# HGRN recurrence: the sample's tiles first, output products and RWKV norm items moved into the prompt's steps

## The chip, the cores and the metric

The kernel is one launch on one core of a Trainium2 chip. The metric is the device time of the launch in microseconds. Everything is fp32.

## What is computed

One encoder layer over two batches with shared weights: a prompt of 1024 tokens and a sample of 512. Each goes through the whole layer alone.

```python
h = _rms_norm(x, norm1_w)
u = einsum('btd,dc->btc', h, w_in)              # D_MODEL 1024
y_a = _rwkv7_mixer(u_r, ...)                    # 8 heads x 64, both directions
y_b = _hgrn2_mixer(u, lb, hgrn_gnorm_w)         # 4 heads x 128, both directions
x = x + einsum('btc,cd->btd', concat([y_a, y_b]), w_out)
h2 = _rms_norm(x, norm2_w)
x = x + _hier_moe(h2, ...)                      # top 1 of 4 groups, top 2 of 8 experts
return _rms_norm(x, final_norm_w)
```

The end of the RWKV mixer works per head: the sum of both directions, minus its mean, over its root mean square, times `lnx_w` plus `lnx_b`, plus a bonus, times a gate. The HGRN mixer is a recurrence in chunks of 32 tokens:

```python
o = A @ v + (q * exp(G)) @ S                    # A: masked q k^T inside the chunk
S = exp(G_last) * S + (k * exp(G_last - G))^T @ v
...
o = o[0] + flip(o[1])                           # sum of the two directions
o = o * rsqrt(mean(o * o) + eps) * gnorm_w * silu(gate)
```

## The kernel before

The program is a chain of blocks with a barrier between them: RWKV projection; RWKV recurrence with the HGRN projection beside it; then the block of this change, `mix_hgrn_project_out`; then the last routing, the experts, and the final norm. The block of this change takes the HGRN recurrence, both norms, the output projection, the second norm and the router.

Tokens are in 12 tiles of 128 (`TILES`): 0 to 7 are the prompt (`TILES_P` = 8), 8 to 11 the sample. The recurrence has 12 **steps** c, one per tile, and in each both directions: direction 0 writes tile c, direction 1 its mirror image, `mirror(c)` (7 - c in the prompt, 19 - c in the sample). So a tile is finished when both it and its mirror image have been a step: tiles 3 and 4 in step 4, 0 and 7 in step 7, 9 and 10 in step 10, 8 and 11 in step 11. `FINISHED` is the list of tiles in that order. The state is set to zero where the sample begins.

A step on TensorE is: `scores` (the masked q k^T of one tile for all 8 heads and directions, `ps_s`), and for each direction `turn_k` (4 transposes of k into `ps_k`), `out` (8 products into `ps_o`), `grow` (4 products k^T v into `ps_k`). VectorE does `prep` (four scalings of k and q of a tile), the mask, and in `grow` the state's update; `out` is copied by ScalarE or, for the second direction that reaches a tile, added by VectorE. The loop runs one tile ahead: pass c issues the scores of c + 1.

Everything else is **filler** for the gaps of the recurrence:

- 12 RWKV norm items (`ITEMS`, 4 pairs of heads x 3 spans of 512 tokens): `r_sum` (GpSimd adds the directions), `r_mean` (TensorE averages within a head into bank `ps_x`, VectorE subtracts), `n_sq` (ScalarE squares), `n_ss` (TensorE sums squares into `ps_y`; VectorE and ScalarE make the root), `n_inv`, `n_wide` (VectorE inverts, ScalarE spreads, TensorE transposes into `ps_x`, VectorE scales, shifts and gates: three operations).
- 12 HGRN norm items, one per finished tile: `n_sq`, `n_ss`, `n_inv`, `n_wide`, with two operations of VectorE at the end.
- per finished tile n (in the order of `FINISHED`) the output products `half` (four pieces of four products with a moving side of 512 columns, into `ps_out`), `x1` (VectorE adds the residual), `msq` and `h2n` (second norm), `turn` (transposes of h2 into `ps_x`), `routed` (router product into `ps_y`), and per pair of tiles `choose`, `weigh`, `rank`, `place`.

The order is written by two functions that every engine's program replays. `fillers()` makes the list of filler pieces, each with a cost in rough TensorE microseconds and the step from which it may run. `schedule()` runs the steps and, at four places (**gaps**) in each, `gap(c, budget)` takes pieces from the head of the list until the budget is spent or the head isn't ready:

```python
def gap(c, budget):
    while rest and budget > 0 and rest[0][3] <= c:
        name, args, cost, _ = rest.pop(0)
        run(name, *args)
        budget -= cost
```

The list begins with the 12 RWKV items; then come HGRN item 0 and, for each n, tile n's products with HGRN item n + 1 and the second norm of tile n - 1 between them. The budget of a gap is 2.0 up to step 4 and 6.0 from there. What is left after step 11 is issued as one tail. A single bank `ps_x` serves `r_mean`, `n_wide` and `turn` one after the other, and each use waits until the one before has been read.

SyncE issues all loads in the same order: k and q of a tile two steps ahead (`load_kq`, 1 MB), v (`load_v`), y of an item two items ahead (`load_y`), gates two norm items ahead (`load_g`, which waits until the item two back has been gated), one of the eight rows of `w_out` with each of the items 0 to 7, then the clearing of the slots, the small weights and three x tiles with items 8 to 10.

## Time and profile before

| | us |
|---|---|
| median of 3 runs | 2493.8 (2487.49 to 2498.68) |
| profiled execution, time | 2501.38 |
| profiled execution, span | 2499.8 |
| TensorE matmul busy | 2314.5 (93%) |
| VectorE busy | 1007.3 (40%) |
| ScalarE busy | 707.9 (28%) |
| GpSimd busy | 394.6 (16%) |
| mean granted TensorE clock | 0.95 |

The profile is one execution, with each engine's instructions in time. PE is TensorE, DVE VectorE, ACT ScalarE, POOL GpSimd, SP SyncE; `L2024` is line 2024 of the kernel. An fp32 matmul appears as two instructions, so x8 are four matmuls. PEclk is the clock that TensorE was granted, as a share of 2.4 GHz; it is either 1.2 or 2.4 GHz at a time. The chain of work that ended last lies in the final norm and says nothing on this block; the block is read from TensorE's timeline between 1281 and 1726 us.

### The profile page before, as it was taken

To read this page: it belongs to the slowest core of one execution; us is meant where nothing else is said; L and a number is where in the kernel's file an instruction comes from. 1 tells how busy PE (TensorE), PEld (TensorE's weight loads), DVE (VectorE), ACT (ScalarE), POOL (GpSimd) and SP (SyncE) were. 2 spreads that over 40 slices of the span, in tenths; PEclk is the share of its full clock that TensorE was granted. 3 is DMA by queue.
4 is the path that set the end of the run, shared out by engine and by line. 5 is a ranking of instruction groups with operands and counts; after the bars stand their busy time and mean duration, and the time that the engine had idled before them with its cause. 6 is when DMAs were issued, how large, how long until landed. Compare 5 with 4: busy or idle time off the path is not lost. (4 is left out here: it accounts for less than half of the span.)

```text
span 2499.8 us, 64602 instructions
## 1 busy us (share of the span) xinstructions
PE 2314.5 (93%) x28038; PEld 1523.8 (61%) x28038; DVE 1007.3 (40%) x2154; ACT 707.9 (28%) x1398; POOL 394.6 (16%) x503
## 2 busy tenths in 40 slices
PE   7989999979999999999978899997799999999991
PEld 4444444436656666556547756764688888888880
DVE  3236666723553654635636534444111111111113
ACT  4124454613453544434612112221000000000002
POOL 0002222200000000000011000001433333333330
PEclk9989999989999999999977899998899999999995
DMA  4113334353243343432357433232799999999976
GB/s 133 34 47 119 122 126 140 127 125 96 66 113 100 90 109 76 111 98 63 102 186 253 138 93 109 90 137 91 285 347 360 334 357 337 356 342 354 340 259 231
DMA packets 351916, 437.01 MB, mean 175 GB/s; under 512 B 164528, under 2 KB 283456, under 8 KB 343488
## 3 DMA queue, kind: packets, MB, share of 16 engines
q1 hardware_dynamic: 335168, 397.94, 47.0%
q0 software_dynamic: 14400, 35.57, 5.6%
q8 instruction: 190, 3.11, 0.5%
q10 hardware_dynamic: 2112, 0.01, 0.1%
q14 instruction: 46, 0.38, 0.0%
HBM read 329.87 MB, written 103.45 MB: 173 GB/s over the span
## 5 line engine op out<-in xcount | busy, mean ns | idle before, releaser
L1124 PE MATMUL m_ps_pp<-hT,r_wcol 128*128 128x512 f32 x864 | 430.9, 623 | 15.3 <-PEq L350 15.1
L491 PE MATMUL r_pp<-hT,r_wcol 128*128 128x512 f32 x720 | 313.3, 595 | 1.5 <-DVE hT L742 1.3
L2554 PE MATMUL e_ps_g<-e_xT,e_wg 128*128 128x128 f32 x2048 | 236.1, 276 | 16.1 <-DVE e_xT L2610 16.1
L2554 PEld LDWEIGHTS e_ps_g<-e_xT,e_wg 128*128 128x128 f32 x2048 | 233.3, 193 | 16.6 <-DVE e_xT L2610 16.6
L2554 PEld LDWEIGHTS e_ps_u<-e_xT,e_wu 128*128 128x128 f32 x2048 | 233.6, 192 | 14.8 <-issue 14.8
L491 PEld LDWEIGHTS r_pp<-hT,r_wcol 128*128 128x128 f32 x720 | 136.6, 192 | 168.2 <-issue 165.9
L1124 PEld LDWEIGHTS m_ps_pp<-hT,r_wcol 128*128 128x128 f32 x864 | 149.0, 191 | 146.7 <-issue 135.7
L2554 PE MATMUL e_ps_u<-e_xT,e_wu 128*128 128x128 f32 x2048 | 233.8, 275 | 0.0
L2563 PE MATMUL e_ps_y<-e_wd,e_hid 128*128 128x512 f32 x512 | 225.1, 592 | 1.1 <-issue 1.1
L2049 PE MATMUL o_ps_out<-o_wout,y 128*128 128x512 f32 x384 | 179.8, 613 | 5.1 <-DVE y L2255 5.1
L2617 DVE TENSOR_SCALAR e_y<-e_ps_y,e_row 128x512 f32<-128x512 f32 x32 | 24.0, 750 | 342.0 <-PE e_ps_y L2563 342.0
L2563 PEld LDWEIGHTS e_ps_y<-e_wd,e_hid 128*128 128x128 f32 x512 | 94.8, 190 | 108.5 <-issue 108.5
L2441 POOL DMA_INDIRECT e_x<-h,e_idx x140 | 136.9, 978 | 60.8 <-issue 31.4
L2595 ACT ACTIVATE e_silu<-e_ps_g 128x512 f32<-128x512 f32 x32 | 19.1, 597 | 423.4 <-PE e_ps_g L2554 423.4
L2049 PEld LDWEIGHTS o_ps_out<-o_wout,y 128*128 128x128 f32 x384 | 72.2, 198 | 79.4 <-issue 79.4
L1832 POOL MEMSET g_mask<- 128x256 f32 x1 | 0.3, 311 | 758.7 <-POOLq L993 758.7
L1300 ACT ACTIVATE m_v<-m_ps_x 32x256 f32<-32x256 f32 x192 | 71.9, 374 | 169.8 <-PE m_ps_x L1184 168.1
L2539 POOL DMA_INDIRECT total<-e_y,e_row x32 | 54.8, 1713 | 317.2 <-DVE e_y L2617 285.6
L724 POOL TENSOR_TENSOR r_spans<-r_spans 128x512 f32<-128x512 f32 x24 | 39.0, 1641 | 409.5 <-DVE r_spans L813 408.4
L2624 DVE TENSOR_TENSOR e_hid<-e_ps_u,e_silu 128x512 f32<-128x512 f32 x32 | 22.1, 692 | 201.6 <-PE e_ps_u L2554 201.6
L2610 DVE STREAM_TRANSPOSE e_xT<-e_x 128x1024 f32<-128x1024 f32 x33 | 67.1, 2034 | 42.5 <-DMA e_x<-h,e_idx 29.3
L1610 POOL DMA_INDIRECT slots<-q_token,dest x24 | 24.9, 1040 | 352.5 <-issue 179.3
(344 smaller groups left out, 3336.5 us busy)
## 6 DMA issues: line engine op xcount, KB each, us to landing
e_wg<-in_moe_w_gate_dram SPq DMA_DIRECT2D x32, 2048.0 KB, 13.1
e_wu<-in_moe_w_up_dram SPq DMA_DIRECT2D x32, 2048.0 KB, 14.5
e_wd<-in_moe_w_down_dram SPq DMA_DIRECT2D x32, 2048.0 KB
r_wcol<-in_w_in_dram SPq DMA_DIRECT2D x35, 512.0 KB, 5.5
ar<-r_ar SPq DMA_DIRECT2D x24, 512.0 KB, 2.7
kb<-r_kb SPq DMA_DIRECT2D x24, 512.0 KB, 2.8
m_ar<-ar SPq DMA_DIRECT2D x48, 256.0 KB, 4.6
m_kb<-kb SPq DMA_DIRECT2D x48, 256.0 KB, 3.5
```

Source lines behind the costliest of these rows:

```text
L491: last = nc.tensor.matmul(pp[k % SPANS][:], wcol[q][:, c], self.hT[:, c, s * SPAN:(s + 1) * SPAN], start=c == 0, stop=c == KT - 1)
L724: nc.gpsimd.tensor_tensor(gx[d][:], gi[d][:], sg[d][:], ALU.subtract).then_inc(*pool_aux.inc(f"gx{d}"))
L1124: last = nc.tensor.matmul(pp[n % 2][:], wcol[(k + 2) % 3][:, c], self.hT[:, c, span(s)], start=c == 0, stop=c == KT - 1)
L1300: last = nc.scalar.activation(out, ps_ru[quad[q]], ACT.Copy)
L1610: self.nc.gpsimd.indirect_dma_start(self.slots, bass.IndirectOffsetOnAxis(ap=self.dest[k][:, t:t + 1], axis=0), self.token[k][:, t], None) ...
L2049: last = nc.tensor.matmul(ps_out[:, h * SPAN:(h + 1) * SPAN], y[:, k, tile(FINISHED[n])], wout[:, k, h * SPAN:(h + 1) * SPAN], start=k == ...
L2441: self.nc.gpsimd.indirect_dma_start(self.e_x[u][:, g], None, self.h2.rearrange("t (q e) -> (t q) e", q=4), bass.IndirectOffsetOnAxis(ap=se ...
L2539: nc.gpsimd.indirect_dma_start(self.total, bass.IndirectOffsetOnAxis(ap=row[u][:, 0:1], axis=0), y[u][:], None, compute_op=ALU.add).then_i ...
L2554: last = nc.tensor.matmul(ps[:, q * P:(q + 1) * P], w[u][:, c, q * P:(q + 1) * P], xT[u][:, c * P:(c + 1) * P], start=c == 0, stop=c == KT ...
L2563: last = nc.tensor.matmul(ps_y[:, n * 512:(n + 1) * 512], hid[u][:, q * P:(q + 1) * P], wd[u][:, q, n * 512:(n + 1) * 512], start=q == 0, ...
L2610: nc.vector.transpose(xT[u][:].rearrange("p (c g j) -> p g c j", g=4, j=CH), x[u][:].rearrange("p g (i c) -> p g c i", c=KT)).then_inc(*dv ...
L2617: return nc.vector.tensor_scalar(y[u][:, 512:], ps_y[:, 512:], gate[u], None, ALU.mult)
```

## The change

`STREAM` gives the order in which the steps take the tiles: the sample's 8 to 11 in steps 0 to 3, then the prompt's 0 to 7 in steps 4 to 11. `FINISHED` follows it: 9, 10 (step 2), 8, 11 (step 3), 3, 4 (step 8), 2, 5, 1, 6, 0, 7 (step 11). The state is zeroed before tile 0 instead of before tile 8. The RWKV items take the sample's span first (items 0 to 3). `norms` is the new common order of the 24 norm items: RWKV items 0 to 3, HGRN item 0, and then, for each of the four sample tiles, the next HGRN item and two of the remaining eight RWKV items. The budgets change, and SyncE's loads of small things are moved to the four early items.

```diff
+STREAM = [*range(TILES_P, TILES), *range(TILES_P)]
+FINISHED = [t for c in STREAM for t in sorted({c, mirror(c)}) if max(t, mirror(t)) == c]
...
+            OF_S = PAIRS * (SPANS - SPANS_P)
+            TILES_S = TILES - TILES_P
+            norms = [("r", k) for k in range(OF_S)] + [("h", 0)]
+            for n in range(TILES_S):
+                norms += [("h", n + 1)] * (n + 1 < TILES_S) + [("r", OF_S + 2 * n), ("r", OF_S + 2 * n + 1)]
+            norms += [("h", n) for n in range(TILES_S, TILES)]
...
                 for n in range(TILES + 1):
-                    norm("n_sq", n + 1)
+                    first, last = (("r", OF_S + 2 * n), ("r", OF_S + 2 * n + 1)) if n < TILES_S else (("", 0), ("", 0))
+                    early = ("h", n + 1) if n + 1 != TILES_S else ("", 0)
+                    if n == TILES_S:
+                        norm("n_wide", "r", ITEMS - 1)
+                        for name in ("n_sq", "n_ss", "n_inv", "n_wide"):
+                            norm(name, "h", n)
+                    norm("n_sq", *early)
+                    norm("r_sum", *first)
+                    if 0 < n < TILES_S:
+                        norm("n_wide", "r", OF_S + 2 * n - 1)
                     late("h2n", n - 1, 0)
                     late("half", n, 3.5, 0, 0)
-                    norm("n_ss", n + 1, 0.9)
+                    norm("n_ss", *early)
+                    norm("r_mean", *first)
+                    norm("n_sq", *first)
...
-                    budget = 2.0 if c < TILES_P // 2 + 1 else 6.0
+                    budget = 2.0 if c < TILES_S // 2 + 1 else 5.0
...
-                        if k < KY:
-                            sp.dma_start(wout[:, k], a["w_out"][0, k * P:(k + 1) * P]).then_inc(wout_loaded, 16)
-                        elif k == KY:
+                        if k < KY // 2:
+                            for c in range(2 * k, 2 * k + 2):
+                                sp.dma_start(wout[:, c], a["w_out"][0, c * P:(c + 1) * P]).then_inc(wout_loaded, 16)
+                        elif k == KY // 2 + 1:
...
-                        elif k == KY + 1:
+                        if k == KY // 2 - 1:
...
-                                self.waits(eng, (wout_loaded, 16 * KY), dve_r.at("gated", ITEMS - 1))
+                                self.waits(eng, (wout_loaded, 16 * KY), dve_r.at("gated", OF_S - 1))
+                            if n == TILES_S:
+                                self.waits(eng, dve_r.at("gated", ITEMS - 1))
...
-                    nc.vector.memset(decay[:, :, SEQ_P // CH:SEQ_P // CH + 1], 0.0).then_inc(cleared, 1)
+                    nc.vector.memset(decay[:, :, 0:1], 0.0).then_inc(cleared, 1)
```

Where the steps indexed a tile by c, they now index it by `STREAM[c]`. The instructions themselves keep their number and shapes; their order changes. (The lines of the changed kernel lie about 30 further down.)

TensorE, third and fourth gap of step 0, before. The last `out` product, then `r_mean` (`o_ps_x<-y,headsum`), `n_ss` (`o_ps_y`), `n_wide` (`ident,o_wide`), `grow` (`o_ps_k<-e_wu,e_wg`) and the three again:

```order
L2019 MATMUL o_ps_o<-e_wu,e_wg 128x128
L2024 MATMUL o_ps_x<-y,headsum 128x512
L2032 MATMUL o_ps_y<-headsum,o_sq 128x2 x4
L2039 MATMUL o_ps_x<-ident,o_wide 128x128 x4
L2008 MATMUL o_ps_k<-e_wu,e_wg 128x128 x4
```

The same place after, up to the scores of step 1:

```order
L2047 MATMUL o_ps_o<-e_wd,e_wu 128x128
L2048 MATMUL o_ps_o<-e_wu,e_wg 128x128
L2068 MATMUL o_ps_x<-ident,o_wide 128x128 x4
L2037 MATMUL o_ps_k<-e_wu,e_wg 128x128 x4
L2015 MATMUL o_ps_s<-e_wg 32x32 x3
```

The two mean and two variance products are gone from here, and the fourth gap is empty.

TensorE, second half of step 4 after, from the last `out` product of direction 1: `r_mean` of an RWKV item, `turn` (`o_ps_x<-ident,o_x`), a `half` (`o_ps_out`), `grow`, `n_wide`, `n_ss`, the router product, the next `n_wide`, and the first `half` of the next tile:

```order
L2048 MATMUL o_ps_o<-e_wu,e_wg 128x128
L2053 MATMUL o_ps_x<-y,headsum 128x512
L2089 MATMUL o_ps_x<-ident,o_x 128x128 x4
L2080 MATMUL o_ps_out<-o_wout,y 128x512 x4
L2037 MATMUL o_ps_k<-e_wu,e_wg 128x128 x4
L2068 MATMUL o_ps_x<-ident,o_wide 128x128 x4
L2061 MATMUL o_ps_y<-headsum,o_sq 128x2 x4
L2096 MATMUL o_ps_y<-o_wr,o_h2T 128x36 x8
L2068 MATMUL o_ps_x<-ident,o_wide 128x128 x4
L2080 MATMUL o_ps_out<-o_wout,y 128x512 x4
```

In the corresponding rows of before (step 6) no RWKV item stands between the products:

```order
L2019 MATMUL o_ps_o<-e_wu,e_wg 128x128
L2008 MATMUL o_ps_k<-e_wu,e_wg 128x128 x4
L2065 MATMUL o_ps_y<-o_wr,o_h2T 128x36 x8
L2049 MATMUL o_ps_out<-o_wout,y 128x512 x4
L2032 MATMUL o_ps_y<-allsum,o_sq 128x1 x4
L2001 MATMUL o_ps_k<-ident,e_wd 128x128 x4
```

TensorE, end of step 8 after, where the first prompt tile is finished (`grow`, `n_ss`, `n_wide`, the first `half` of that tile, scores):

```order
L2037 MATMUL o_ps_k<-e_wu,e_wg 128x128 x4
L2061 MATMUL o_ps_y<-allsum,o_sq 128x1 x4
L2068 MATMUL o_ps_x<-ident,o_wide 128x128 x4
L2080 MATMUL o_ps_out<-o_wout,y 128x512 x4
L2015 MATMUL o_ps_s<-e_wg 32x32 x3
```

Before, at the end of step 10, where the first sample tile is finished, halves of an earlier tile and a `turn` lie between the same three:

```order
L2008 MATMUL o_ps_k<-e_wu,e_wg 128x128 x4
L2049 MATMUL o_ps_out<-o_wout,y 128x512 x4
L2032 MATMUL o_ps_y<-allsum,o_sq 128x1 x4
L2058 MATMUL o_ps_x<-ident,o_x 128x128 x4
L2049 MATMUL o_ps_out<-o_wout,y 128x512 x4
L2039 MATMUL o_ps_x<-ident,o_wide 128x128 x4
```

Here the halves that stood between the norm's products are gone: the sample's are used up two steps earlier.

## Rows read from the trace of the kernel before

**Rows 1.** By stretch: length, busy (count) by engine, then PEclk, DMA share, GB/s.

```profile
1290.20:1314.70 24.50, 20.95 (x149) 16.86 (x149) 11.74 (x20) 5.82 (x10) 6.17 (x5) 0.57 0.93 291
1314.70:1344.80 30.10, 26.38 (x212) 22.83 (x212) 19.56 (x39) 7.50 (x16) 3.85 (x3) 0.73 0.71 233
1344.80:1372.15 27.35, 23.42 (x210) 20.35 (x209) 20.07 (x37) 7.79 (x17) 5.68 (x4) 0.81 0.90 295
1372.15:1388.66 16.51, 15.38 (x184) 14.41 (x184) 12.19 (x23) 4.93 (x10) 0.00 (x0) 0.94 0.78 246
1388.66:1400.77 12.11, 10.72 (x153) 10.22 (x153) 9.29 (x17) 2.39 (x4) 0.00 (x0) 1.00 0.52 155
1400.77:1420.44 19.67, 14.19 (x165) 13.48 (x164) 9.68 (x22) 2.66 (x5) 0.00 (x0) 0.87 0.38 108
1420.44:1725.50 305.06, 291.55 (x1742) 191.59 (x1740) 124.33 (x363) 63.88 (x121) 17.17 (x16) 0.95 0.34 108
sum 435.30, PE 402.60 PEld 289.74 DVE 206.86 ACT 94.96 POOL 32.87; mean PE 57.51 PEld 41.39 DVE 29.55 ACT 13.57 POOL 4.70
```

**Rows 2.** TensorE's timeline, step 0: start, length, instruction, [idle before].

```profile
1327.86 1.02 PE L2024 MATMUL o_ps_x<-y,headsum 128*128 128x512 f32 x2
...
1329.93 0.63 PE L2039 MATMUL o_ps_x<-ident,o_wide 128*128 128x128 f32 x4 [0.26 <-DVE y L2217]
1330.39 0.60 PE L2001 MATMUL o_ps_k<-ident,e_wd 128*128 128x128 f32 x4
...
1332.62 1.02 PE L2024 MATMUL o_ps_x<-y,headsum 128*128 128x512 f32 x2
...
1337.88 1.09 PE L2039 MATMUL o_ps_x<-ident,o_wide 128*128 128x128 f32 x4 [3.46 <-DVE y L2217]
...
1340.47 1.91 PE L2024 MATMUL o_ps_x<-y,headsum 128*128 128x512 f32 x2
```

**Rows 3.** VectorE's timeline, step 0.

```profile
1328.06 1.12 DVE L2198 SCALAR_TENSOR_TENSOR e_wg<-e_wg,g_upto,o_ps_k 128x128 f32<-128x128 f32 x4 [1.54 <-PE o_ps_k L2008]
...
1335.92 1.21 DVE L2181 TENSOR_TENSOR e_wu<-e_wg,g_upto 128x1024 f32<-128x1024 f32 x1
1337.06 0.68 DVE L2217 SCALAR_TENSOR_TENSOR y<-o_ps_x,y 128x512 f32<-128x512 f32 x1
```

**Rows 4.** TensorE's timeline, steps 3 and 10.

```profile
1397.50 0.66 PE L2001 MATMUL o_ps_k<-ident,e_wd 128*128 128x128 f32 x4 [1.22 <-DVE e_wg L2198]
...
1629.52 0.66 PE L2001 MATMUL o_ps_k<-ident,e_wd 128*128 128x128 f32 x4 [1.22 <-DVE e_wg L2198]
```

**Rows 5.** Instructions on tile y (min/median/max ns), RWKV norm items.

```profile
L2237 DVE SCALAR_TENSOR_TENSOR y<-y,o_lnw,o_ps_x x12: 706/744/749, 1313.1 to 1389.6; 128x512 f32<-128x512 f32 x12
L2240 DVE SCALAR_TENSOR_TENSOR y<-y,o_lnb,o_bv x12: 752/752/753, 1313.9 to 1390.4; 128x512 f32<-128x512 f32 x12
L2243 DVE TENSOR_TENSOR y<-y,o_gt x12: 691/691/1641, 1314.7 to 1391.2; 128x512 f32<-128x512 f32 x12
```

**Rows 6.** VectorE's timeline, end of step 4.

```profile
1418.24 0.16 DVE L2223 TENSOR_SCALAR o_var<-o_ps_y 128x4 f32<-128x4 f32 x1
```

**Rows 7.** TensorE's timeline, from the end of step 4.

```profile
1414.86 1.05 PE L2032 MATMUL o_ps_y<-allsum,o_sq 128*128 128x1 f32 x8 [0.61 <-ACT o_sq L2102]
1419.56 1.11 PE L2039 MATMUL o_ps_x<-ident,o_wide 128*128 128x128 f32 x4 [3.65 <-ACT o_wide L2112]
...
1427.74 1.09 PE L2001 MATMUL o_ps_k<-ident,e_wd 128*128 128x128 f32 x4
1428.62 5.41 PE L2049 MATMUL o_ps_out<-o_wout,y 128*128 128x512 f32 x8
```

**Rows 8.** Groups by line: busy, mean ns, idle before.

```profile
L2049 PE MATMUL o_ps_out<-o_wout,y 128*128 128x512 f32 x384 | 179.8, 613 | 5.1 <-DVE y L2255 5.1
L2065 PE MATMUL o_ps_y<-o_wr,o_h2T 128*128 128x36 f32 x192 | 24.2, 285 | 0.7 <-ACT o_h2T L2127 0.7
```

**Rows 9.** Who waited for whom, TensorE, 1440 to 1650.

```profile
PE o_ps_out L2049 <- DVE y L2255: 5.1, 2, 4.3
```

More of the change, by code:

```diff
@@ L1698, in mix_hgrn_project_out @@
             FILLED = 1 + 2 * NC + 2 * (NC - 1)
-            is_r = lambda k: k < ITEMS
+            OF_S = PAIRS * (SPANS - SPANS_P)
[4 more added lines that the diff above has]
+            norms += [("h", n) for n in range(TILES_S, TILES)]
+            nth = {item: k for k, item in enumerate(norms)}
+            is_r = lambda k: norms[k][0] == "r"
+            g_bytes = lambda k: sum(32 if is_r(i) else 16 for i in range(k % RING_G, k + 1, RING_G))
+            r_span = lambda k: (SPANS_P + k // PAIRS) % SPANS
+            step_at = STREAM.index
             span = lambda s: slice(s * SPAN, (s + 1) * SPAN)
@@ L1753, in fillers @@
                         route("place", n - 1)
-                    norm("n_inv", n + 1)
+                    norm("n_inv", *early)
                     late("half", n, 3.5, 0, 1)
-                    norm("n_wide", n + 1, 1.1)
+                    norm("n_wide", *early)
+                    norm("n_ss", *first)
+                    norm("r_sum", *last)
                     route("choose", n, 1)
                     late("half", n, 3.5, 1, 0)
+                    norm("n_inv", *first)
+                    norm("r_mean", *last)
+                    norm("n_sq", *last)
                     route("choose", n, 2)
@@ L1763, in fillers @@
                     late("half", n, 3.5, 1, 1)
+                    norm("n_wide", *first)
+                    norm("n_ss", *last)
+                    norm("n_inv", *last)
                     late("x1", n, 0)
@@ L1856, in r_sum @@
                     def r_sum(k):
-                        u, rows = k % RING_B, split(y[:, k % PAIRS, span(k // PAIRS)])
+                        u, rows = k % RING_B, split(y[:, k % PAIRS, span(r_span(k))])
                         self.waits(pool, (y_loaded[u], 32 * (k // RING_B + 1)))
@@ L1894, in load_g @@
                         else:
-                            t = FINISHED[k - ITEMS]
-                            back = k - RING_G
-                            self.waits(sp, dve_r.at("gated", back) if is_r(back) else dve_h.at("gated", back - ITEMS))
+                            t = FINISHED[norms[k][1]]
                             sp.dma_start(by_k(gt[u][:]), self.hgate[:, :, tile(t)].rearrange("j p t -> p j t")
@@ L2023, in r_mean @@
                         self.waits(eng, pool_sum.at("sum", k), bank_x.free(("mean", k)))
-                        nc.tensor.matmul(ps_x[:], self.headsum[:], y[:, k % PAIRS, span(k // PAIRS)], start=True, stop=True
+                        nc.tensor.matmul(ps_x[:], self.headsum[:], y[:, k % PAIRS, span(r_span(k))], start=True, stop=True
                                          ).then_inc(bank_x.made, 1)
@@ L2214, in r_mean @@
                     def r_mean(k):
-                        rows = y[:, k % PAIRS, span(k // PAIRS)]
+                        rows = y[:, k % PAIRS, span(r_span(k))]
                         self.waits(eng, bank_x.full(("mean", k)))
```

81 lines of the change are left out of this document (40 added, 41 removed).

## Prediction

> **What bounds the kernel now.** I read the page's slices first, then TensorE's timeline of the stage that the change touches, cut at the first score matmul of each recurrence step. Step c is the pass c of the loop; it begins with the scores of tile c + 1, so step 0 begins at 1314.70 us. The dense part of the stage runs from 1290.2 to 1725.5, and in these 435.3 us TensorE is busy for 402.6 [rows 1]. It is the bound in every stretch, but not evenly: in steps 0 and 1 (30.10 and 27.35 us) the granted clock is 0.73 and 0.81 and nearly 4 us each are idle, while step 3, which has no filler, takes 12.11 us at clock 1.00 with 10.72 busy. Steps 5 to 11 and the tail behind the recurrence are one row, 305.06 us with 291.55 busy at 0.95: the output products fill them.
>
> The change removes no matmul. So a gain can only come from idle time and from low clock, and I account for both by place. A gap is one of the four places of a step where filler is issued.
>
> **What steps 0 to 2 give back.** Before, they carry most of the RWKV norm items 3 to 11. After it only what is left of items 2 and 3 lies there, and steps 1 and 2 run without filler. Step 0 loses these pieces. In its second gap, the mean product of an item, some 0.9 us (1.02 by its row, a part of it beside the next). In its third, a mean product, a variance product and a wait: from 1332.62 to 1337.88 is 5.26 us, of which 3.46 is a wait for VectorE's mean subtraction, which stands behind the four scalings of the next tile (the last of them 1.21 us, the subtraction begins at 1337.06) [rows 2, 3]. The transpose and the state product behind that wait took 1340.47 - 1337.88 = 2.59 us; the transpose's row says 1.09 where the one at 1329.93 says 0.63, so they ran at the lower clock, and half, 1.3, falls away with the wait. The fourth gap goes whole, 1340.47 to 1344.80, 4.3 us. That is 11.8 of 30.1, and 18.3 us are left. Step 1 becomes what step 3 is now: 12.11 instead of 27.35. Step 2 becomes what step 4 is now: 19.67 us (no filler, then the norm of the first finished HGRN tile) instead of 16.51. Before, steps 3 and 4 come on top ahead of the first output product. So up to it there were 30.10 + 27.35 + 16.51 + 12.11 + 19.67 = 105.7 us, and 18.3 + 12.1 + 19.7 = 50.1 come in their place: **55.6 less**.
>
> Something of this goes to SyncE's queue. The w_out rows now come two to an item, and all eight, the small weights and three x tiles are issued within four items, that is by the first gap of step 0; in the stretch ahead of step 0 the DMA engines are at 0.93 with 291 GB/s already [rows 1]. The gates of item 3 and the prompt items' first loads are queued behind this. I charge 2.4 us (bounds 0, if VectorE gets the gates in time as now, and 7, for 2 MB more ahead of them at those 291 GB/s). **53.2 less.**
>
> **What the later part gains in length.** (a) Two more steps lie in it. At full clock a step is 10.72 us of matmuls [rows 1]. A step without filler also has a wait of 1.2 us for the state's update, seen in step 3 and again in step 10, where the filler had run out [rows 4]. By the order, before has steps 3, 4 and 10 without filler, after has 1, 2, 7 and 8: the sample's tiles are used up with step 6, and the first prompt tiles are finished only in step 8. 2 x 10.72 + 1.6 = **23.0 more**.
>
> (b) Eight items. From the mean product at 1327.86 over the variance product and the transpose to 1330.39 are 2.53 us, 0.26 of them a wait [rows 2]: 2.27 each, **18.2 more**. VectorE's and ScalarE's part of an item lies beside the products.
>
> (c) Waits around these items. In steps 4 to 6 the mean product is directly followed by transposes of h2, which want the same bank; it is free once VectorE has subtracted the mean. In a first gap that is 0.69 and the way there and back, 0.9 us idle, three times; in a third gap VectorE has the last scaling ahead (1.21, of which the mean product covers 0.9), 1.3 us idle, twice. At a step's end, the variance product of an item is followed by that same item's transpose: between the two VectorE has the state update, 1.12 us, and the three operations of the earlier item, 0.74 + 0.75 + 0.69 [rows 3, 5], and from the variance operation to the transpose are another 1419.56 - 1418.24 = 1.3 [rows 6, 7]; with two ways of 0.2 it makes 5.0. Covered are 3.0, by the earlier item's transpose (0.46), the variance product (0.8) and the router product (24.2 / 12 = 2.0 by its group, 1.7 at full clock) [rows 8]. That leaves 2.0, in steps 4 and 5. In step 3 no router product lies there, 3.7 are idle, but the wait of 4.3 for the first residual sum [rows 9] runs beside it and comes no second time. 2.7 + 2.6 + 4.0 = **9.3 more** (bounds: 3, if VectorE is mostly ahead, by the wait of 0.26 on the same bank [rows 2]; 18, if each wait costs as much again in clock).
>
> (d) A second uncovered chain. At the end of step 8 the order puts the variance product, the transpose and the first output product of tile 3 directly behind each other. Before, this happens once, in step 4; in step 10 the output halves of tile 7 lie between. Its price is read in step 4: 0.61 us wait for the square and 3.65 for the spread roots [rows 7]. Where there the scores follow, the output product now waits until VectorE has gated the tile, two operations (0.74 and 0.69 by the like ones of an item [rows 5]) and a way of 0.3: 1.7. Idle 6.0. Behind it the matmuls run at the lower clock: the scores took 7.30 us (1420.44 to 1427.74), the transposes 0.88, half of which is clock, 4.1, and eight product instructions 5.41 [rows 7] against 8 x 179.8 / 384 = 3.7 by their group [rows 8]: 5.8. Together **11.8 more** (bounds 0, if the chain is as hidden as in step 10 of before, and 14).
>
> **Sum**: -53.2 + 23.0 + 18.2 + 9.3 + 11.8 = **+9.1 us**. The profiled execution has a span of 2499.8 and a time of 2501.4; it would come to 2510.5. The median of the three runs is 2493.8, 7.6 below the profiled one, and the forecast stands there: 2502.9 us. The rest of the program (RWKV ahead, routing and experts behind) keeps its instructions, and the first expert's weights, issued at the recurrence's end, come some 20 us of product work earlier; nothing waited for them.
>
> **A page against a row.** In step 0 the clock is 0.73 over 30.10 us [rows 1]. The Trainium skill, "TensorE: Matmul & The Clock Gate", section "Terms", puts the loss at the throttled time times (1 - K/N), which at half rate is half of it. An estimate by that page: 0.27 / 0.5 of 30.10 is 16.3 us throttled, 8.1 lost, idle time counted with it. By my rows it is 26.38 busy less 19.8 for a step and four items, 6.6. By the page the front gives back 1.5 more, and the sum would be +7.6.
>
> **The rivals.** *Slower: the clock falls in the steps without filler.* For it: step 4 runs at 0.87, and step 1 will follow a step 0 that is slow for half of its time. Against it: step 3 ran at 1.00 behind the same waits. If steps 1, 7 and 8 ran at three quarters, each would have 14.3 us of matmuls instead of 10.7: 3 x 3.6 = 10.8 more, 2514; with the upper bounds of (c) and of the queue (8.7 and 4.6), 2527. It decides against "no change" once a tenth of these steps' 32 us of work is slow (3.4 us more make the +12.5). The Trainium skill, same page, section "HAM oscillation — how this bites in real kernels", describes such a pattern: bursts with a wait ahead of each start slow again every time.
>
> *Faster: the chains cost little.* The products hide the waits of (c) to their lower bound, and the chain of step 8 is hidden: -55.6 + 23.0 + 18.2 + 3 + 0 = -11.4, 2482; if the 13 us of idle that steps 5 to 11 show (305.06 - 291.55) shrink by a quarter too, 2479. For it: VectorE is busy for only 124 of 305 us there. Against it: the chain in step 4 was as bare as this one, and VectorE was idle there too.
>
> *The change doesn't do what it says:* a prompt item is late (its loads pass SyncE behind gate, x and h2 waits) and holds back the products. Its loads are issued two items ahead, at least 10 us; it would cost 10 to 20 us, and belongs to the slower side.
>
> **How the numbers follow.** Forecast (savings and costs cancel to within 12 us): 0.5. Slower, by clock or late loads: 0.36. Faster, by hidden chains: 0.14. About 0.5% (12.5 us) is what a measurement can tell from no change, so same 0.5, slower 0.36, faster 0.14. The range reaches to 2479 below, and to 2521 above, between the clock's 2514 and 2527.
>
> **What would show it.** Step 0 near 18 us and step 1 near 12; the first output product some 53 us earlier; no filler in steps 7 and 8 and, at the end of step 8, 6 us idle on TensorE ahead of the output product; waits of 1 to 2 us ahead of h2 and item transposes in steps 4 to 6; the dense part's end near 1735. The prediction is wrong if steps 1, 7 and 8 show a clock well below 1, or if steps 3 to 6 show none of these waits.

## The result and the profile after

| | before, us | after, us |
|---|---|---|
| median, first comparison (7 runs each) | 2494.19 | 2508.41 (2498.26 to 2520.64) |
| median, second comparison (31 and 12 runs) | 2496.69 | 2509.52 (2498.11 to 2513.93) |
| profiled execution, time | 2501.38 | 2519.91, and 2513.09 in a second profile (e9_again) |

The ratio is 1.0062 (95% interval 1.0032 to 1.0092) in the first comparison and 1.0040 (1.0022 to 1.0058) in the second, 13 to 14 us by the medians. The forecast was 9.1 us more, ratio 1.0036. The change costs about half a per cent: both intervals lie above 1, and the bound of 0.5% that the prediction set for "same" lies between the two values. Two executions are outliers and are left out of the ratios: one of 3914 us among the 31 here and one of 5914 us in e6_items_apart.

The profile after, cut at the first score matmul of each pass (columns as in [rows 1]). The rows are the stretch ahead of step 0, then steps 0 to 9 one by one, then steps 10 and 11 with the tail:

```profile
1291.00:1315.46 24.46, 19.76 (x146) 16.22 (x146) 11.68 (x20) 5.82 (x10) 5.63 (x5) 0.64 1.07 350
1315.46:1332.22 16.76, 15.53 (x184) 14.56 (x183) 12.75 (x25) 4.47 (x9) 2.34 (x2) 0.93 0.82 243
1332.22:1351.41 19.19, 12.16 (x153) 11.66 (x153) 9.29 (x17) 2.39 (x4) 0.00 (x0) 0.82 0.65 216
1351.41:1371.24 19.83, 14.36 (x165) 13.48 (x164) 9.69 (x22) 2.66 (x5) 0.00 (x0) 0.86 0.39 107
1371.24:1415.01 43.77, 40.40 (x234) 27.04 (x233) 19.87 (x37) 7.24 (x15) 2.54 (x2) 0.83 0.46 134
1415.01:1456.85 41.84, 37.47 (x250) 25.45 (x249) 17.18 (x34) 9.10 (x18) 2.53 (x2) 0.88 0.43 138
1456.85:1501.52 44.67, 40.29 (x250) 27.85 (x249) 17.08 (x34) 8.58 (x17) 2.54 (x2) 0.81 0.40 126
1501.52:1538.31 36.79, 33.80 (x233) 24.53 (x233) 17.64 (x61) 10.51 (x19) 0.00 (x0) 0.83 0.32 105
1538.31:1552.30 13.99, 12.77 (x154) 12.38 (x153) 7.64 (x16) 2.39 (x4) 4.08 (x4) 0.83 0.38 96
1552.30:1578.32 26.02, 18.94 (x174) 14.23 (x173) 12.48 (x26) 3.18 (x6) 0.00 (x0) 0.80 0.37 112
1578.32:1609.32 31.00, 31.00 (x233) 21.96 (x232) 12.94 (x28) 5.06 (x11) 0.00 (x0) 0.94 0.22 70
1609.32:1743.53 134.21, 133.35 (x641) 80.69 (x640) 57.12 (x206) 34.04 (x64) 13.06 (x12) 1.00 0.36 124
sum 452.53, PE 409.82 PEld 290.05 DVE 205.35 ACT 95.44 POOL 32.72; mean PE 34.15 PEld 24.17 DVE 17.11 ACT 7.95 POOL 2.73
```

Read it against [rows 1] in three pieces. **The front** (steps 0 to 2, up to the first output product) takes 1371.24 - 1315.46 = 55.8 us, where steps 0 to 4 took 105.7: 50 us given back. **The rest** takes 1743.53 - 1371.24 = 372.3 instead of 305.1: 67 us more. Begin and first stretch add 0.8. That is the 18 us between the two profiled executions. The stage from 1291.00 on is 17.2 us longer than before's (452.53 against 435.30). Of the same matmuls TensorE is busy 7.2 us longer (409.82 against 402.60): that part is clock. The other 10.0 are idle, 42.7 us against 32.7.

TensorE's timeline has the waits: in step 1, at the end of step 3, ahead of the h2 transposes of step 4 (those of step 5 wait as long), ahead of the router product at the end of step 4, and three in the chain at the end of step 8. The mean product at 1420.28 is there for its length, which the section on e2_apart takes up:

```profile
1342.15 1.12 PE L2030 MATMUL o_ps_k<-ident,e_wd 128*128 128x128 f32 x4 [5.81 <-DVE e_wg L2230]
...
1409.18 0.66 PE L2068 MATMUL o_ps_x<-ident,o_wide 128*128 128x128 f32 x4 [3.38 <-ACT o_wide L2144]
...
1420.28 2.06 PE L2053 MATMUL o_ps_x<-y,headsum 128*128 128x512 f32 x2
1423.21 1.08 PE L2089 MATMUL o_ps_x<-ident,o_x 128*128 128x128 f32 x4 [0.88 <-DVE y L2249]
...
1438.69 1.02 PE L2053 MATMUL o_ps_x<-y,headsum 128*128 128x512 f32 x2
1440.93 0.63 PE L2089 MATMUL o_ps_x<-ident,o_x 128*128 128x128 f32 x4 [1.22 <-DVE y L2249]
...
1449.39 2.15 PE L2096 MATMUL o_ps_y<-o_wr,o_h2T 128*128 128x36 f32 x16 [2.28 <-issue]
...
1564.75 1.05 PE L2061 MATMUL o_ps_y<-allsum,o_sq 128*128 128x1 f32 x8 [0.61 <-ACT o_sq L2134]
1569.45 1.11 PE L2068 MATMUL o_ps_x<-ident,o_wide 128*128 128x128 f32 x4 [3.65 <-ACT o_wide L2144]
1572.18 6.21 PE L2080 MATMUL o_ps_out<-o_wout,y 128*128 128x512 f32 x8 [1.61 <-issue]
```

The wait of 5.81 in step 1 is VectorE's: its timeline shows it waiting for the gates of item 3, and SyncE's queue shows why these are late. They are issued behind the router's weights and three loads of x.

```profile
1339.59 0.75 DVE L2272 SCALAR_TENSOR_TENSOR y<-y,o_lnb,o_bv 128x512 f32<-128x512 f32 x1 [5.68 <-DMA o_gt<-rgate]
```

```profile
1325.99 2.09 SPq L1996 DMA_DIRECT2D o_wr<-in_router_expert_w_dram  x1
1328.12 3.85 SPq L1935 DMA_DIRECT2D o_x<-in_x_sample_dram  x3
1332.02 1.63 SPq L1923 DMA_DIRECT2D o_bv<-bonusv  x1
1333.69 0.43 SPq L1924 DMA_DIRECT2D o_gt<-rgate  x1
```

**How far one profile carries.** The second profile of the same kernel (e9_again) has the same idle in every step from 2 on, to 0.01 us, but another clock. Its steps 3 to 6 as one row, its steps 8 and 9, and its sum:

```profile
1371.78:1534.21 162.43, 147.30 (x962) 102.02 (x961) 71.79 (x166) 35.43 (x69) 7.61 (x6) 0.87 0.42 130
```

```profile
1546.76:1572.08 25.32, 18.23 (x174) 14.01 (x173) 12.49 (x26) 3.18 (x6) 0.00 (x0) 0.87 0.38 115
1572.08:1603.06 30.98, 30.98 (x233) 22.39 (x233) 12.94 (x28) 5.07 (x11) 0.00 (x0) 0.94 0.22 71
...
sum 445.43, PE 406.34 PEld 288.15 DVE 205.41 ACT 95.55 POOL 32.66; mean PE 33.86 PEld 24.01 DVE 17.12 ACT 7.96 POOL 2.72
```

Steps 3 to 6 took 162.4 us here and 167.1 in the first profile. So a stretch of one profile can be read for idle to a tenth of a us, but for clock only to some 5 us; where a verdict hangs on clock I go by the ratios. In this second profile the front (1316.19 to 1371.78) gives back 105.7 - 55.6 = 50.1, and the rest (to 1737.27) costs 365.5 - 305.1 = 60.4.

### The profile page after: what moved, and what is told of

Read it like the earlier page. It is cut to its first block and busy times, and to the rows that moved or that the text cites. A ratio compares the mean times of both kernels' runs of the same rounds, so it can differ in the third digit from the quotient of the medians.

```text
span 2518.3 us, 64603 instructions
## 1 busy us (share of the span) xinstructions
PE 2324.1 (92%) x28038; PEld 1526.7 (61%) x28038; DVE 1005.0 (40%) x2154; ACT 707.9 (28%) x1398; POOL 393.9 (16%) x503
## 5 line engine op out<-in xcount | busy, mean ns | idle before, releaser
L492 PEld LDWEIGHTS r_pp<-hT,r_wcol 128*128 128x128 f32 x720 | 138.0, 194 | 169.6 <-issue 167.1
L2080 PE MATMUL o_ps_out<-o_wout,y 128*128 128x512 f32 x384 | 187.9, 636 | 1.6 <-issue 1.6
L2622 ACT ACTIVATE e_y<-e_ps_y,e_row 128x512 f32<-128x512 f32 x32 | 22.0, 687 | 205.9 <-PE e_ps_y L2594 205.9
```

Source lines behind the costliest of these rows:

```text
L492: last = nc.tensor.matmul(pp[k % SPANS][:], wcol[q][:, c], self.hT[:, c, s * SPAN:(s + 1) * SPAN], start=c == 0, stop=c == KT - 1)
L2080: last = nc.tensor.matmul(ps_out[:, h * SPAN:(h + 1) * SPAN], y[:, k, tile(FINISHED[n])], wout[:, k, h * SPAN:(h + 1) * SPAN], start=k == ...
```

## Experiments

My theory after the result: the loss lies in the RWKV pieces between the output products and in the chain of step 8, each wait costing as much again in clock. The rivals: it lies in the order of tiles alone, in the late gates, or in the bare steps. (A bare step has no filler.)

**e1_tiles_only: the order of tiles without the move of items.** All 12 RWKV items stay at the head, and the rows of `w_out` are loaded one to an item again. The budget of 5.0 stays. (The main lines of the edit.)

```diff
-            OF_S = PAIRS * (SPANS - SPANS_P)
+            OF_S = ITEMS
...
-                norms += [("h", n + 1)] * (n + 1 < TILES_S) + [("r", OF_S + 2 * n), ("r", OF_S + 2 * n + 1)]
+                norms += [("h", n + 1)] * (n + 1 < TILES_S)
...
```

> One part of the change alone: the sample's tiles come first, but all 12 RWKV norm items stay at the head of the filler, with the w_out rows one to an item as before. Theory (the costs add up by place): steps 0 to 2 take about 30 + 27 + 24 us instead of 16.8 + 19.2 + 19.8 of the changed kernel, the waits ahead of the h2 and item transposes in steps 3 to 6 (9.7 us) and the wait for the gates in step 1 (5.7) are gone, the eight items' 18 us leave the later part, and one more step is without filler. The chain without cover at the end of step 8 (5.9 idle, some 5 in clock) stays. Stage 10 to 13 us longer than the kernel before, time ratio 1.004 to 1.005. Rival (the loss lies in the items between the products): the stage is as long as before, within 3 us.

Measured: 2488.16 against 2491.49, ratio 0.9994 (0.9974 to 1.0014). I expected a loss and there is none. The new order of tiles together with its budget of 5.0 costs nothing; the half per cent comes with the move of the items and of the `w_out` rows. What the order costs by itself is not shown: e11_before_thin below gains 0.3% in the old order by a smaller budget alone, so the order may cost something that the budget paid. The old order with a budget of 5.0 was not run.

**e2_apart: the pieces of the first four tiles' filler apart.** An output half (or, where there is none, a variance product) between a mean product and the h2 transposes, and between the variance product and the transpose of one item; the residual sum right behind the last half. From the fifth tile on the h2 transposes stay where they were.

```diff
+                    late("h2n", n - 1, 0)
+                    late("half", n, 3.5, 0, 0)
                     if 0 < n < TILES_S:
                         norm("n_wide", "r", OF_S + 2 * n - 1)
-                    late("h2n", n - 1, 0)
-                    late("half", n, 3.5, 0, 0)
...
-                    late("turn", n - 1, 1.1, 0)
+                    if n >= TILES_S:
+                        late("turn", n - 1, 1.1, 0)
...
                     late("half", n, 3.5, 0, 1)
+                    if n < TILES_S:
+                        late("turn", n - 1, 1.1, 0)
+                    norm("n_ss", *first)
                     norm("n_wide", *early)
-                    norm("n_ss", *first)
...
-                    late("turn", n - 1, 1.1, 1)
+                    if n >= TILES_S:
+                        late("turn", n - 1, 1.1, 1)
                     late("half", n, 3.5, 1, 1)
+                    late("x1", n, 0)
+                    if n < TILES_S:
+                        late("turn", n - 1, 1.1, 1)
+                    norm("n_ss", *last)
                     norm("n_wide", *first)
-                    norm("n_ss", *last)
                     norm("n_inv", *last)
-                    late("x1", n, 0)
```

> Changed kernel, with filler pieces of the first four tiles put in another order: an output half, and where there is none a variance product, now stands between an item's mean product and the h2 transposes and between an item's variance product and its transpose; the residual sum comes right behind the last half. Theory: the waits of 3 x 0.88 and 2 x 1.22 ahead of the h2 transposes and of 3.38 + 2.28 + 2.28 at the steps' ends shrink to under 3 us together, and the clock drops behind them go with them: the stage 8 to 14 us shorter than the changed kernel, ratio to before about 1.002. Rival (VectorE is simply behind there): the waits move to other places and the stage is within 3 us of the changed kernel's.

Measured: 2486.47, ratio 0.9980 (0.9961 to 0.9999): the whole loss is gone, and more than I expected. **e5_turns_apart** moves the two `turn` lines alone (the h2 transposes), **e6_items_apart** makes the other moves.

> The changed kernel with one edit of e2_apart alone: in the sample's tiles the h2 transposes stand behind the next output half, no longer between it and a mean product; the items' variance products and transposes stay where the changed kernel has them. Theory (each wait costs itself and as much again in clock): the five waits of 0.9 and 1.2 us ahead of the h2 transposes go (5.1 us idle), and with the clock 10 to 12 us: ratio to the kernel before 1.002, about half of what e2_apart gained over the changed kernel. Rival (the clock stays low as long as any of the waits is left): only the 5 us of idle go, clock of steps 3 to 5 still 0.81 to 0.88, ratio 1.004. Second rival: it is all in these waits, ratio 0.998 as in e2_apart.

> The changed kernel with the other edit of e2_apart alone: the variance product of an item stands ahead of the transpose of the one before it, an output half or the residual sum between an item's own two; the h2 transposes stay right behind the mean products. Theory: the 3.4 and 2.3 us waits at the step ends go in part, the 0.9 and 1.2 us waits ahead of the h2 transposes stay; idle of steps 3 to 5 falls from 12.1 to about 8, and 8 to 10 us are saved with the clock, ratio 1.002 to 1.003. Rival (clock stays low): 4 us, ratio 1.0045. If the one edit and the other together give less than e2_apart's 20 us, the two kinds of wait hold the clock down jointly.

Measured: e5 1.0034 (1.0019 to 1.0049), e6 1.0020 (1.0003 to 1.0037). Steps 3 to 6 as one row, of e5, of e6 and of e2:

```profile
1367.94:1526.19 158.25, 146.00 (x961) 101.64 (x960) 71.88 (x166) 35.55 (x69) 7.62 (x6) 0.88 0.44 134
```

```profile
1363.40:1516.86 153.46, 141.19 (x962) 97.37 (x961) 70.59 (x163) 34.77 (x69) 7.59 (x6) 0.91 0.44 136
```

```profile
1368.31:1512.99 144.68, 138.84 (x962) 98.74 (x961) 71.95 (x166) 34.73 (x69) 7.63 (x6) 0.91 0.47 146
```

Idle is length less the first busy number: 15.1 us in the changed kernel, 12.3 with either edit, 5.8 with both. Each edit alone takes away 2.9 us, together 9.3. With one edit the other kind of wait stays and small new ones appear: e5 waits 3.38 and 2.21 us at the ends of steps 3 and 4 and twice 0.78 ahead of a norm's transpose, e6 keeps 0.88 and 1.22 ahead of the h2 transposes and has 1.16 ahead of an output half. Against e9_again, length falls by 162.4 - 144.7 = 17.8 us for 9.3 us of idle. The remaining 8.5 are busy time of the same 962 instructions, so clock. Against the first profile length falls by 22.4 us. By the ratios, 0.6 to 0.8% of the whole, e2_apart is worth 15 to 20 us.

So the order of the pieces is worth about twice the idle that it takes away. That each wait costs as much again in clock, as my theory had it, is not shown. The busy time falls by 1.3 us with e5, 6.1 with e6 and 8.5 with both, though e5 and e6 take away equal idle; differences of this size also lie between two profiles of one kernel. And in the timeline above the mean product at 1420.28 takes 2.06 us where the one at 1438.69 takes 1.02: the clock was at 1.2 GHz before the wait of 0.88 at 1423.21, with no wait since 1409.18, behind the scores, four transposes and the variance product (0.50 from 1421 to 1427). After the wait of 1.22 at 1440.93 it stayed at 2.4 GHz until behind the router product (1.00 from 1428 to 1450). What lowered it at 1420 was not tried.

**e3_held: the first prompt tile's norm inside the last sample tile's products,** so that the chain of step 8 lies behind halves.

```diff
-                norms += [("h", n + 1)] * (n + 1 < TILES_S) + [("r", OF_S + 2 * n), ("r", OF_S + 2 * n + 1)]
+                norms += [("h", n + 1)] + [("r", OF_S + 2 * n), ("r", OF_S + 2 * n + 1)]
...
-                    early = ("h", n + 1) if n + 1 != TILES_S else ("", 0)
+                    early = ("h", n + 1)
...
```

> Changed kernel, but the norm of the first prompt tile stands in the filler ahead of the last sample tile's products and the last two RWKV items, which so are held back until step 8, as the halves of tile 7 were in the kernel before. Theory: the chain at the end of step 8 (0.61 + 3.65 + 1.61 idle, and the lower clock behind it) is covered, 10 to 12 us less; one or two more steps are without filler (1.2 wait each, and the clock may fall there), 2 to 4 more: stage 6 to 10 shorter than the changed kernel's, ratio about 1.003. Rival (clock falls in steps without filler): steps 6 to 8 show a clock under 0.9 and the stage is as long as the changed kernel's or longer.

Measured: 2507.47, ratio 1.0075 (1.0052 to 1.0098), no gain. The chain is gone from step 8 (1.2 us idle instead of 7.1), but the held-back item now stands in step 9 with its own waits, 3.9 and 2.3 us, and step 9 is 7.4 us idle:

```profile
1558.29 0.63 PE L2085 MATMUL o_ps_x<-ident,o_x 128*128 128x128 f32 x4 [3.94 <-DVE y L2245]
...
1568.45 2.82 PE L2092 MATMUL o_ps_y<-o_wr,o_h2T 128*128 128x36 f32 x16 [2.29 <-issue]
```

The wait was moved, not covered. The rival's sign is there too: steps 6 and 7, without filler, ran at 0.69 and 0.87, step 8 at 1.00, and the stage took 446.1 us, as long as the changed kernel's 445.4 in e9_again. How much of the missing gain is the moved wait and how much the clock of the bare steps, one profile doesn't separate.

**e4_later_x: the three x loads an item later in SyncE's queue.**

```diff
+                        if k == KY // 2:
                             for n in range(RING_X):
                                 load_x(n)
```

> Changed kernel, with SyncE's three loads of x moved from the fourth to the fifth RWKV item, out of the way of the gates of item 3. Theory: these gates are issued 3.9 us earlier and have 1.5 MB less ahead of them, so VectorE's wait of 5.68 and TensorE's of 5.81 in step 1 shrink to 0 to 2 us, and the lower clock behind them goes: the stage 5 to 8 us shorter, ratio about 1.003 to 1.004. Rival (the bandwidth, not the order, is short): the wait stays above 4.

Measured: 2502.94, ratio 1.0057 (1.0034 to 1.0079). Step 1 is 3.0 us idle instead of 7.0 or 4.8 in the two profiles of the changed kernel, yet the ratio shows no gain. The late gates are real: in the profiles with the x loads in their old place (after, e9_again, e2_apart, e7_warm, e10_thin) step 1 idles 4.8 to 8.4 us, in those with the later place (e4_later_x, e8_spread, e12_best) 2.4 to 3.0. They are a small part, as e2_apart keeps them and is faster than this run.

**e7_warm: matmuls that nobody reads, in the chain of step 8.** They take up its waits without changing what waits for what, so only the clock can answer. (Eight of the twelve; the other four, `keep_warm(4)`, stand ahead of the first output half of that tile.)

```diff
+                        if k == nth["h", TILES_S]:
+                            keep_warm(8)
                         self.waits(eng, act_wide.at("wide", k), bank_x.free(("wide", k)))
```

> The changed kernel with 12 matmuls more, whose results are never read (ident by w_out, 128x128 by 256 columns, into a bank that the recurrence has free): eight between the variance product and the transpose of the first prompt tile at the end of step 8, four ahead of its first output half. They fill waits of 3.65 and 1.6 us that TensorE has there. Theory (nearly half of the price of that chain is the clock behind it): idle of step 8 falls from 7.1 to 3 or less, steps 8 and 9 get a clock of 0.95 or more instead of 0.80 and 0.94, and the time falls by 3 to 5 us, ratio 1.004 to 1.0045. Rival (the clock there was low before the waits came, as the bare steps lower it): the clock of step 8 stays below 0.87, the extra matmuls cost up to 2 us, ratio 1.006 to 1.007.

Measured: 2506.29, ratio 1.0029 (1.0011 to 1.0047). Steps 8 and 9:

```profile
1540.93:1563.97 23.04, 21.13 (x198) 17.29 (x197) 12.48 (x26) 3.18 (x6) 0.00 (x0) 1.00 0.40 127
1563.97:1593.27 29.30, 29.30 (x233) 21.35 (x232) 12.94 (x28) 5.06 (x11) 0.00 (x0) 1.00 0.24 75
```

Both steps run at 2.4 GHz (clock 1.00), with 24 instructions more. Against e9_again they are 56.3 - 52.3 = 4.0 us shorter, against the first profile 4.7. With the unfilled chain the two steps took 56.3 us in e1_tiles_only, e2_apart and e4_later_x too, so this is more than the scatter. It is the clock's share of that chain, measured by itself. The gain of the whole kernel, 0.1 to 0.3%, lies within the intervals.

**e10_thin: 3.0 instead of 5.0 us of filler to a gap up to step 8,** so that no step is bare.

```diff
-                    budget = 2.0 if c < TILES_S // 2 + 1 else 5.0
+                    budget = 2.0 if c < TILES_S // 2 + 1 else 3.0 if c < 9 else 5.0
```

> The changed kernel with 3.0 instead of 5.0 us of filler to a gap up to step 8, and nothing else: the same pieces in the same sequence, but the recurrence's own matmuls come more often between them, and steps 7 and 8 are no longer bare. Theory (what costs is that dependent pieces stand directly behind each other): most waits of steps 3 to 6 fall into two gaps and are covered; only the chain at the end of step 8 stays at 7.1 us idle; ratio 0.998 to 1.000. Rival (the placing of pieces, e2, and the chain, e3, are what e8_spread lives on): ratio 1.003 or more.

Measured: 2505.61, ratio 1.0039 (1.0019 to 1.0058), the rival's value. Step 8 now has all kinds of wait at once, 12.2 us idle. With these three come 3.47 ahead of the variance product and 1.61 ahead of the output half:

```profile
1520.15 0.63 PE L2089 MATMUL o_ps_x<-ident,o_x 128*128 128x128 f32 x4 [0.88 <-DVE y L2249]
...
1530.40 3.60 PE L2096 MATMUL o_ps_y<-o_wr,o_h2T 128*128 128x36 f32 x16 [2.29 <-issue]
...
1547.91 1.11 PE L2068 MATMUL o_ps_x<-ident,o_wide 128*128 128x128 f32 x4 [3.92 <-ACT o_wide L2144]
```

The idle of steps 3 to 8 is 25.3 us, and 23.4 in e9_again. Spreading filler over bare steps is worth nothing here while dependent pieces follow each other.

**e8_spread: e2, e3 and e4 together, and the budget of 3.0.** (The last item's transpose is placed ahead of the first prompt product.)

> The changed kernel with all the edits so far and a smaller budget: pieces apart (e2), the three x tiles an item later (e4), the first prompt tile's norm ahead of the last sample tile's products (e3), and 3.0 in place of 5.0 us of filler to a gap up to step 8, so that no step behind the first products is bare. Theory (bare steps and bare waits cost more than the items' waits): steps 3 to 8 all show a clock of 0.9 or more and under 2.5 us idle each, the 7.1 us of idle at the end of step 8 are gone, stage some 12 us shorter than e2's 429, ratio 0.993 to 0.995. Rival (thin filler leaves each step with its own waits for VectorE): idle is only spread out, ratio 0.998 or more.

Measured: 2481.81, ratio 0.9938 (0.9914 to 0.9963), as the theory had it, and the best of the study together with e12_best. Of its steps 3 to 8, step 3 missed the forecast clock (0.83), and steps 5 and 7 idled 3.0 and 2.9 us. Steps 7 and 8 and the sum:

```profile
1469.55:1490.71 21.16, 18.28 (x195) 15.63 (x194) 9.08 (x16) 5.38 (x10) 1.27 (x1) 1.00 0.50 145
1490.71:1505.93 15.22, 14.00 (x162) 11.54 (x161) 9.21 (x21) 2.54 (x5) 0.00 (x0) 1.00 0.45 135
...
sum 417.58, PE 390.97 PEld 281.35 DVE 204.92 ACT 94.45 POOL 32.62; mean PE 32.58 PEld 23.45 DVE 17.08 ACT 7.87 POOL 2.72
```

The stage is 17.7 us shorter than before's 435.3 [rows 1]: 6.1 by idle (26.6 against 32.7) and 11.6 by clock (391.0 busy against 402.6).

**e11_before_thin: does the kernel before gain from thin filler alone?**

```diff
-                    budget = 2.0 if c < TILES_P // 2 + 1 else 6.0
+                    budget = 2.0 if c < TILES_P // 2 + 1 else 3.6
```

> The kernel before with 3.6 instead of 6.0 us of filler to a gap from step 5 on, and nothing else. Theory (thinner filler hides the h2 and norm waits of the dense steps there too): idle of steps 5 to 9 falls from 11.6 to under 6 us, no step behind step 4 bare, ratio 0.994 to 0.997; then the gain of e8_spread comes from the budget and needs no other order of tiles. Rival (before's dense steps are good as they are, its bare steps 3 and 4 and the norm items at the front are what it pays for): ratio 0.999 to 1.001.

Measured: 2487.77, ratio 0.9967 (0.9943 to 0.9992). The idle of steps 5 to 9 falls from 11.6 to 5.4 us. These steps now hold less filler, so the whole later part is the fairer row; first steps 5 to 9, then step 5 to the stage's end:

```profile
1418.81:1578.55 159.74, 154.36 (x1089) 106.64 (x1088) 67.19 (x155) 29.37 (x57) 4.09 (x4) 0.92 0.32 100
1418.81:1716.71 297.90, 290.92 (x1741) 189.57 (x1741) 124.55 (x363) 63.60 (x121) 17.17 (x16) 0.95 0.34 110
```

Against [rows 1], 305.06 us with 291.55 busy, it is 7.2 us shorter, and 6.5 of them are idle: here the waits cost hardly more than themselves. So about half of what e8_spread gains is to be had in the old order of tiles, by one number. There no item stands between products; that this is why thin filler covers here and not in e10_thin is argued, not shown.

**e12_best: e8_spread with eight unread matmuls in the chain at the end of step 2.**

```diff
+                        if k == nth["h", 0]:
+                            keep_warm(8)
```

> e8_spread with eight matmuls more, never read (ident by w_out, 128x128 by 256 columns, into the scores' bank), between the variance product and the transpose of the first HGRN tile's norm at the end of step 2, where e8_spread waits for 3.65 us and then shows a clock of 0.50 from 1360 to 1368. Theory (the clock follows this wait, as at the end of step 8 in e7_warm): idle of step 2 falls from 5.5 to 2 or less, step 3 gets a clock of 0.95 or more and is 5 us shorter, ratio 0.9915 to 0.993. Rival (the clock is low there since steps 1 and 2 are bare): clock of step 3 stays near 0.83, ratio 0.994 or more.

Measured: 2482.36, ratio 0.9935 (0.9909 to 0.9961), the same as e8_spread. Steps 3 to 5 and the sum:

```profile
1362.00:1389.98 27.98, 27.98 (x210) 18.96 (x209) 12.43 (x25) 4.53 (x9) 1.27 (x1) 1.00 0.58 186
1389.98:1416.09 26.11, 24.58 (x211) 18.63 (x211) 14.59 (x29) 6.94 (x15) 1.26 (x1) 0.93 0.65 198
1416.09:1450.08 33.99, 31.00 (x212) 22.38 (x211) 14.46 (x27) 6.73 (x13) 2.54 (x2) 0.80 0.39 122
...
sum 417.33, PE 393.82 PEld 282.86 DVE 204.47 ACT 94.74 POOL 32.86; mean PE 32.82 PEld 23.57 DVE 17.04 ACT 7.90 POOL 2.74
```

Step 3 does what the theory says: clock 1.00 instead of 0.83, 5.2 us shorter. But step 5, with the idle it had in e8_spread (3.0 us), has 0.80 instead of 0.94 and is 4.5 us longer, and steps 7 and 8 lose 3.3. The local gain is clear in this profile, and the total is nil. Whether the clock would have fallen in step 5 in any case, as it does in one execution and not in another, or fell because it had not fallen earlier, one profile of each doesn't settle.

**e9_again: the changed kernel unedited.**

> The changed kernel once more, unedited, as the yardstick of this batch and for a second profile. The first profiled execution took 2519.9 us, 11.5 above its own median; e7_warm, which is the same up to step 7, had the same idle in steps 3 to 7 but 172.7 us instead of 181.1. Theory (the clock differs between executions, the idle doesn't): idle of steps 1 to 8 within 1 us of the first profile's, the stage 8 to 12 us shorter where the time is near the median, ratio 1.004 to 1.007. Rival (the first profile is typical): stage 450 or more again.

Measured: as told above. The idle came out as the theory had it, but for step 1 (4.8 instead of 7.0 us); the stage of 445.4 us was 7 us shorter than the first.

## Why the prediction came out near, point by point

The sign, the size within 5 us and, but for 3 us, the front came out. The later part came out in its sum and not in its parts: the forecast had 16.9 us more idle there and 45.4 more busy time, 62.3 in all. Measured were 10.8 more idle in both profiles, and 49.6 and 56.5 more busy, 60.4 and 67.2 in all. So idle was overestimated by 6 us and clock underestimated by 4 to 11, and that the two offset each other is luck.

- **Front, -53.2.** Measured -50 in both profiles. Step 0 came to 16.8 and 19.4 us (forecast 18.3), step 2 to 19.8 and 18.2 (19.7). Step 1 missed: 19.2 and 18.0 instead of 12.1, 4.8 to 7.0 us of it idle where [rows 4] had 1.2. The charge for SyncE's queue, 2.4, was under half of its price; the bounds 0 to 7 held it, and by e4_later_x the x loads cause most of this idle. Part of the miss is clock: step 1 was at 0.82 and 0.81 where the forecast took a step at 1.00.
- **(a) Two more steps, +23.0.** The bare step 7 took 14.0 and 12.6 us; forecast 12.1. (The 1.6 in this term stands for one more wait, which [rows 4] price at 1.2.)
- **(b) Eight items, +18.2.** At 2.4 GHz their pieces kept their lengths: in the first profile five of the eight mean products took 1.0 to 1.1 us, as in [rows 2]. The other three took 1.9 to 2.1, at the lower clock, which the term had left out.
- **(c) Waits around the items, +9.3: the step that failed is that it gave them no clock.** Its idle was near: the h2 transposes wait 0.88 three times and 1.22 twice, 5.1 us (forecast 5.3), and the step ends 2.3, 2.3 and 1.8 (forecast 2.0, 2.0 and none), ahead of the router product and not of the item's transpose; the 3.38 of step 3 stands in for the old 4.3. But steps 3 to 6 ran at 0.84 and 0.87 over all, and the sum had no clock for them. The rows under e2_apart show what another order of these pieces wins back: 17.8 us (22.4 against the first profile) with 9.3 us of idle, and 0.6 to 0.8% of the whole by the ratios. That is the size of the upper bound of 18, but not by its reason, "if each wait costs as much again in clock": part of the low clock stood ahead of the waits, and what lowered it there stays open. The Trainium skill, "TensorE: Matmul & The Clock Gate", section "HAM oscillation — how this bites in real kernels", tells of waits between bursts of matmuls, each followed by a slow start, and the trace agrees for the chain of step 8: behind the wait of 3.65 the clock over step 8 was 0.80 and 0.87, and 1.00 with the wait filled.
- **(d) The chain of step 8, +11.8.** The waits are 0.61, 3.65 and 1.61, together 5.9 (forecast 6.0), and the clock's share is 4.0 to 4.7 by e7_warm (forecast 5.8).
- **What offset it.** The sum let the dense steps' own waits stand. Before, there are two in step 6 and one of 3.52 us in step 7, where the rank product waits for VectorE's logits; after, the first two are gone and that product waits 0.3. The first three lines are of before, the last of after:

```profile
1484.96 3.67 PE L2049 MATMUL o_ps_out<-o_wout,y 128*128 128x512 f32 x8 [0.73 <-DVE y L2255]
...
1496.43 0.66 PE L2039 MATMUL o_ps_x<-ident,o_wide 128*128 128x128 f32 x4 [0.87 <-ACT o_wide L2112]
...
1537.57 0.43 PE L1568 MATMUL o_ps_y<-q_picked,q_strict 128*128 128x64 f32 x2 [3.52 <-DVE logits L2272]
```

```profile
PE o_ps_y L1569 <- DVE logits L2303: 0.3, 1, 0.3
```

  With one more of 0.74 in step 8, which is gone too, that is 5.6 of the 6 us by which idle was overestimated. With (c) at 17.8 and (d) at 10, the later part would be 69 us longer; it was 60 in the second profile and 67 in the first. These waits account for 5.6 of the difference. The rest is of the size by which the clock differs between executions, and stays open.
- **The rivals.** Steps 1, 7 and 8 did run at 0.80 to 0.92, as the slower rival had it, and this is one of the two signs by which the prediction called itself wrong. The forecast took them at full clock. It cost less than the rival's 3.6 us a step: steps 1 and 7 have 12.2 to 13.2 and 11.3 to 12.8 us busy where a step at full clock has 10.72. And e10_thin, without bare steps 7 and 8, is no faster than e9_again, and e2_apart, which keeps them, wins everything back. The faster rival's hidden chains did not come: (c) and (d) had all their idle. But its other half, that the idle of the dense steps shrinks, did. The items were not late, except for the gates of item 3.
- **The profile's offset.** I took the median 7.6 us below the profiled time. For the first profile of the changed kernel it lay 11.5 below, for the second 3.6.

## What to carry to other kernels

When small dependent products are put between large ones, write the order so that one large product stands between any two pieces that hand data over through another engine: that alone moved this kernel by 0.6 to 0.8%. In a forecast, give such places clock as well as idle. Here the two together came to about twice the idle in e2_apart and to 1.7 times in the chain of step 8 (5.9 us idle, 4.0 to 4.7 of clock), but to 1.1 times in e11_before_thin, so it is a range and not a price. A piece moved away from one chain makes its own wait where it lands, so look for the next wait before counting the gain, and test the cheap number (here the filler of a gap) on the kernel before too. Compare idle time between profiles, and leave clock to many runs.

## What the runs showed of the hardware

**The granted clock fell while TensorE was busy without a break.** In e1_tiles_only, at the first bare step, after a wait of 0.74 us (columns as in [rows 1]):

```profile
1489.00:1492.00 3.00, 2.26 (x25) 2.08 (x25) 2.29 (x6) 0.78 (x1) 0.00 (x0) 1.00 0.01 3
1492.00:1495.00 3.00, 3.00 (x81) 2.94 (x80) 1.89 (x14) 1.86 (x4) 0.00 (x0) 0.61 0.64 180
1495.00:1498.00 3.00, 3.00 (x16) 2.94 (x15) 0.00 (x0) 0.00 (x0) 0.30 (x1) 0.50 0.01 3
1498.00:1501.00 3.00, 3.00 (x16) 3.00 (x16) 1.23 (x1) 0.60 (x1) 2.39 (x3) 0.50 0.24 33
```

The engine had run two steps with output products at 1.00, then came the router product, the wait, the rank products and the scores, and it was at 1.2 GHz from about 1493 to 1503. That step took 16.5 us for the work that the next did in 11.8. The wait ahead was a fifth of the one in the chain of step 8, so a long wait is not needed. In the changed kernel the clock fell at 1420 us with no wait in the 11 us before, as told under e2_apart. Here router and rank products and the scores stood ahead of the fall, there the scores, four transposes and a variance product; whether they or something else brought the clock down was not tried.

**Equal work and equal idle do not give equal clock.** Step 5 of the changed kernel, 4.38 us idle each time, took 44.7, 43.5 and 40.6 us at 0.81, 0.84 and 0.92 in the profiles of after, e9_again and e7_warm (where it is unedited). The two profiles of the changed kernel, after and e9_again, differ by 7.1 us in the whole stage: 3.5 by clock, and 3.6 by idle that lies ahead of step 2.
